# Layer 1's memory projections in quarters, placed in the head loop and in waits behind it

## What was changed

SyncE's slots of layer 1: unit 9 goes to `extra`, and every unit behind it moves one slot back in the order, so that it can be loaded one unit earlier. TensorE: the fourteen quarters of units 6 to 8 and of the first half of 9 are done by `memory_quarter(1, ...)`, namely 2, 2, 1, 2, 1, 2, 1, 0 in the eight iterations and three behind the loop; the last two quarters of unit 9 go by `late_quarter` into the norm ahead of the cross-attention and into its softmax. Behind the loop and in that norm 4 instead of 14 `keep_clock` matmuls are left. ScalarE reads units 6 and 7 in iterations 1 and 4 and units 8 and 9 behind the square root of the head norm; VectorE reads the two late quarters. `unit` is gone.

```diff
--- before.py
+++ after.py
@@ -360,7 +360,7 @@
             return col_unit(a["xa_wo"][L], u - 14, False)
 
         UNIT_SLOTS = ((0, 1, 2, 3, 4, 5, 1, 2, 3, None, 4, 5, 0, 1, 2, 3),
-                      (0, 1, 4, 5, 2, 3, 0, 1, 4, 5, 2, 3, 0, 1, 4, 5))
+                      (0, 1, 4, 5, 2, 3, 0, 1, 4, None, 5, 2, 3, 0, 1, 4))
         CONV_SLOT = 0
 
         def slot(L, u):
@@ -524,8 +524,10 @@
                         sp.wait_ge(taps_done, 1)
                     elif L == 0 and u >= SLOTS:
                         sp.wait_ge(proj_done, u - SLOTS + 2 if u < 9 else u - SLOTS + 1 if u < 12 else u - SLOTS)
+                    elif (L, u) == (1, 9):
+                        sp.wait_ge(y_done, NE - 1)
                     elif u >= SLOTS:
-                        sp.wait_ge(proj_done, L * PROJ + u - SLOTS + 1)
+                        sp.wait_ge(proj_done, L * PROJ + u - SLOTS + (u < 9))
                     elif L > 0:
                         continue
                     load_unit(L, u)
@@ -541,8 +543,7 @@
                 load_w2(L, 1)
                 sp.wait_ge(xo_done, 4 * (L + 1))
                 load_w13(L, 2)
-                if L == 0:
-                    sp.wait_ge(late_done, 2)
+                sp.wait_ge(late_done, 2 * (L + 1))
                 load_w2(L, 2)
                 for e in range(NE):
                     sp.wait_ge(w13_free, L * NE + e + 1)
@@ -813,8 +814,11 @@
 
                 if u < 8:
                     read_unit_T(1, u, kmem[:, 4 * (u - 6):4 * (u - 5), :])
+                elif u == 8:
+                    read_unit(1, u, vmem[:, :, 0:512])
                 else:
-                    read_unit(1, u, vmem[:, :, 512 * (u - 8):512 * (u - 7)])
+                    act.wait_ge(proj_done, PROJ + 10)
+                    own.inc(s.activation(vmem[:, 0, 512:1024], pair(PROJ + 9)[:, 0, :], ACT.Copy), proj_read_act)
 
             def mixer1():
                 act.wait_ge(t5_stored, 16)
@@ -839,8 +843,8 @@
                     act.wait_ge(dat_done, j + 1)
                     own.inc(s.activation(aTD[:, :, 0:i + 1, :], bank(6)[:, 0:2 * P * (i + 1)].rearrange(
                         "p (h a b) -> p h a b", h=2, b=P), ACT.Copy), dat_read)
-                    if j % 2 == 1 and j < DH - 1:
-                        read_memory(6 + j // 2)
+                    if j in (1, 4):
+                        read_memory(6 + j // 4)
                     act.wait_ge(do_done, j + 1)
                     own.inc(s.activation(od[:, i, 2 * hp * P:2 * (hp + 1) * P], bank(7)[:, 0:2 * P], ACT.Copy), do_read)
 
@@ -859,9 +863,10 @@
                 split(1, 10, 0)
                 act.wait_ge(do_read, DH)
                 own.inc(s.activation(odsq, od[:, :, :], ACT.Square), o_sq)
-                read_memory(9)
                 act.wait_ge(oms_ready, 2)
                 own.inc(s.activation(ort, oms, ACT.Sqrt), ort_ready)
+                read_memory(8)
+                read_memory(9)
                 for b in range(4):
                     act.wait_ge(ot_done, 2 + b)
                     turn_hi(bank(4 + b).rearrange("p (f t) -> p f t", f=2), b, sub)
@@ -1001,12 +1006,12 @@
                 step(v.reciprocal(rs, rt), rs_ready)
                 if n < N_FINAL:
                     step(v.tensor_scalar(dst[:, 1, :], src[:, 1, :], rs[:, 1:2], None, ALU.mult), xs_dve)
-                if n == N_XA0:
-                    read_late(0)
-
-            def read_late(i):
-
-                dve.wait_ge(late_done, i + 1)
+                if n in (N_XA0, N_XA1):
+                    read_late(n != N_XA0, 0)
+
+            def read_late(L, i):
+
+                dve.wait_ge(late_done, 2 * L + i + 1)
                 own.inc(v.tensor_copy(vmem[:, 1, 512 + i * S:512 + (i + 1) * S], bank(2 * i)[:, 0:S]), late_read)
 
             def turn_lo_part(L, t_, b, src, gain=None, waits=True):
@@ -1211,8 +1216,7 @@
                     step(v.reciprocal(xrc[:, 2 * c:2 * c + 2], xsum[:, 2 * c:2 * c + 2]))
                     own.inc(v.tensor_tensor(px[:, c, :, :], px[:, c, :, :],
                                             xrc[:, 2 * c:2 * c + 2].unsqueeze(2).to_broadcast([P, 2, M]), ALU.mult), xp_ready)
-                if L == 0:
-                    read_late(1)
+                read_late(L, 1)
                 for b_ in range(4):
                     turn_lo_part(L, T_XO, b_, bank(4 + b_))
                 add_unit(L, 14)
@@ -1428,8 +1432,8 @@
                 dst = norm_buffers(n)[1]
                 if n == N_MEM:
                     pe.wait_ge(lo_ready, 4)
-                if n == N_XA0:
-                    late_quarter(0)
+                if n in (N_XA0, N_XA1):
+                    late_quarter(n != N_XA0, 0)
                     keep_clock(4)
                 elif n > N_MEM:
                     keep_clock(14)
@@ -1470,40 +1474,20 @@
                                            stop=(k == KD - 1 and i == 2), skip_group_check=True)
                     ins.then_inc(piece_used if k < KD - 1 else proj_done, 1)
 
-            def unit(L, u, src, transposed, part=None):
-
-
-                pj = L * PROJ + u
-                if pj >= 2:
-                    wait_read(pe, *divmod(pj - 2, PROJ))
-                pe.wait_ge(landed[slot(L, u)], arrival(L, u))
-                w = ring[:, slot(L, u), :].rearrange("p (k n) -> p k n", k=KD)
-                dst = pair(pj)
-                if transposed:
-                    for f in range(4) if part is None else (2 * part, 2 * part + 1):
-                        for k in range(KD):
-                            ins = t.matmul(dst[:, f // 2, (f % 2) * S:(f % 2 + 1) * S], w[:, k, f * P:(f + 1) * P],
-                                           src[:, k, :], start=(k == 0), stop=(k == KD - 1))
+            def memory_quarter(L, u, q, dst=None):
+
+                s_, pj = slot(L, u), L * PROJ + u
+                w = (extra[:, :] if s_ is None else ring[:, s_, :]).rearrange("p (k n) -> p k n", k=KD)
+                wait_read(pe, *divmod(pj - 2, PROJ))
+                if s_ is None:
+                    pe.wait_ge(extra_in, 16 * (6 * L + 1))
                 else:
-                    for b in range(TB) if part is None else (part,):
-                        for k in range(KD):
-                            ins = t.matmul(dst[:, b, :], src[:, k, b * P:(b + 1) * P], w[:, k, :],
-                                           start=(k == 0), stop=(k == KD - 1))
-                if part != 0:
-                    ins.then_inc(proj_done, 1)
-
-            def memory_quarter(u, q, dst=None):
-
-                w, arrived = (extra[:, :], extra_in) if slot(0, u) is None else (ring[:, slot(0, u), :], landed[slot(0, u)])
-                w = w.rearrange("p (k n) -> p k n", k=KD)
-                wait_read(pe, 0, u - 2)
-                pe.wait_ge(arrived, 16 if slot(0, u) is None else arrival(0, u))
+                    pe.wait_ge(landed[s_], arrival(L, u))
+                o_ = pair(pj)[:, q // 2, (q % 2) * S:(q % 2 + 1) * S] if dst is None else dst
                 for k in range(KD):
                     if u < 8:
-                        ins = t.matmul(pair(u)[:, q // 2, (q % 2) * S:(q % 2 + 1) * S], w[:, k, q * P:(q + 1) * P],
-                                       memT[:, k, :], start=(k == 0), stop=(k == KD - 1))
+                        ins = t.matmul(o_, w[:, k, q * P:(q + 1) * P], memT[:, k, :], start=(k == 0), stop=(k == KD - 1))
                     else:
-                        o_ = pair(u)[:, q // 2, (q % 2) * S:(q % 2 + 1) * S] if dst is None else dst
                         ins = t.matmul(o_, memT[:, k, (q // 2) * P:(q // 2 + 1) * P], w[:, k, (q % 2) * S:(q % 2 + 1) * S],
                                        start=(k == 0), stop=(k == KD - 1))
                 if dst is not None:
@@ -1511,10 +1495,10 @@
                 elif (u, q) == (9, 1) or (u < 9 and q == 3):
                     ins.then_inc(proj_done, 1)
 
-            def late_quarter(i):
-
-                wait_read(pe, 0, (10, 13)[i])
-                memory_quarter(9, 2 + i, bank(2 * i)[:, 0:S])
+            def late_quarter(L, i):
+
+                wait_read(pe, L, (10, 13)[i])
+                memory_quarter(L, 9, 2 + i, bank(2 * i)[:, 0:S])
 
             def mixer0():
                 def level(lev):
@@ -1583,7 +1567,7 @@
                 def fill(n):
 
                     for _ in range(n):
-                        memory_quarter(*quarters.pop(0))
+                        memory_quarter(0, *quarters.pop(0))
 
                 for lev, n in enumerate((2, 1, 2, 1, 2, 1, 1)):
                     fill(n)
@@ -1641,13 +1625,19 @@
 
                 wait_read(pe, 1, 3)
                 pe.wait_ge(t5_ready, 1)
+                quarters = [(6 + i // 4, i % 4) for i in range(14)]
+
+                def fill(n):
+
+                    for _ in range(n):
+                        memory_quarter(1, *quarters.pop(0))
+
                 scores(0)
                 scores(1)
                 for j in range(DH):
```

(17 more changed lines are left out.)

## The program it belongs to

```python
def diff_attention(h, w_qkv, w_out, ...):              # layer 1's mixer, 8 heads, 2 softmax maps each
    q, k, v = jnp.split(h @ w_qkv, 3, axis=-1)
    ...
        s = einsum(q, k) * scale + bias
        p = softmax(where(rel >= 0, s, NEG_BIG))
        a = p[:, :, 0] - lam * p[:, :, 1]
        o = a @ v
    o = rms_norm(o, subln_g) * (1.0 - lam_init)
    return o.reshape(B, S, DA_HEADS * DA_VDIM) @ w_out

def memory_cross_attention(h, mem_n, wq, wkv, wo):
    q = (h @ wq).reshape(B, S, XA_HEADS, XA_HEAD_DIM)
    k, v = jnp.split(mem_n @ wkv, 2, axis=-1)          # does not depend on h
    s = einsum(q, k) * (XA_HEAD_DIM ** -0.5)
    return (softmax(s) @ v).reshape(B, S, D_MODEL) @ wo
# then a mixture of 16 experts, top 2
```

## The kernel as it stood

| | |
|---|---|
| time, median of 3 runs | 1078.42 us (1070.79 to 1080.13) |
| the profiled execution's own time | 1072.49 us |
| its span in the trace | 1070.7 us |
| TensorE matmuls busy | 976.7 us, 91% |
| VectorE, ScalarE, GpSimd busy | 349.9, 343.0, 307.4 us |
| chain that ended last | TensorE 73%, DMA 13%, VectorE 6%, ScalarE 4% |
| read from HBM | 275.62 MB |

### Profiler output for the unedited kernel

How to read it: one execution, slowest core, us unless ns; L and a number is a source line. 1 busy time by engine, 2 the same in 40 slices (tenths; PEclk the granted TensorE clock), 3 DMA queues, 4 the chain that set the end, 5 groups by cost and what they waited for, 6 DMA issues and landing times.

```text
span 1070.7 us, 15980 instructions
## 1 busy us (share of the span) xinstructions
PE 976.7 (91%) x6349; PEld 695.1 (65%) x6360; DVE 349.9 (33%) x721; ACT 343.0 (32%) x598; POOL 307.4 (29%) x293
## 2 busy tenths in 40 slices
PE   5999998999889999888799999899979997999994
PEld 4987887798665555455399785578856554455451
DVE  3251454303453333223400234332163332133134
ACT  5655314545511111101445433554531110011012
POOL 3875642755210000000197400464701000000000
PEclk9999999999989999999999999999989998999998
DMA  9994532430739999999986424244274999799740
GB/s 332 394 280 158 182 133 79 157 133 26 312 139 427 425 419 427 425 425 424 389 288 192 158 81 155 79 159 157 76 316 177 423 427 425 302 427 425 325 161 40
DMA packets 54677, 280.45 MB, mean 262 GB/s; under 512 B 2472, under 2 KB 3504, under 8 KB 38064
## 3 DMA queue, kind: packets, MB, share of 16 engines
q1 hardware_dynamic: 53088, 276.55, 65.9%
q10 hardware_dynamic: 1488, 2.48, 0.7%
HBM read 275.62 MB, written 1.06 MB: 258 GB/s over the span
## 4 chain that ended last, share of the span: by engine, by line
PE 73%; DMA 13%; DVE 6%; ACT 4%; issue 2%; SPq 1%; POOL 1%; DVEq 0%; ACTq 0%; POOLq 0%
PE ps L1469 22%; PE ps L1769 17%; DMA ring<-in_moe_w 12%; PE ps L1795 9%; PE ps L1485 3%; PE ps L1503 3%; PE ps L1490 3%; PE ps L1804 2%; PE ps L1714 1%; PE ps L1559 1%; PE ps L1698 1%; PE ps L1441 1%; PE ps L1753 1%; SPq L521 1%; PE ps L1541 1%
## 5 line engine op out<-in xcount | busy, mean ns | idle before, releaser
L654 POOL TENSOR_TENSOR arena_r<-ring,arena_r 128x512 fp32r<-128x512 f32 x112 | 145.5, 1309 | 189.8 <-ACT arena_r L704 183.7
L1769 PE MATMUL ps<-ring,arena 128*64 128x256 f32 x1536 | 180.1, 389 | 15.5 <-DMA ring<-in_moe_w 15.5
L1769 PEld LDWEIGHTS ps<-ring,arena 128*64 128x64 f32 x1536 | 111.8, 140 | 83.6 <-issue 35.0
L617 POOL COPY arena<-arena 128x256 f32 x64 | 24.0, 403 | 422.5 <-PE ps L1769 307.7
L654 POOL TENSOR_TENSOR vmem_r<-ring,kmem_r 128x512 fp32r<-128x512 f32 x80 | 106.6, 1348 | 77.8 <-ACT kmem_r L704 73.5
L1795 PE MATMUL ps<-ring,xs 128*64 128x512 f32 x384 | 89.4, 608 | 8.3 <-DVE xs L1328 4.5
L1342 DVE SCALAR_TENSOR_TENSOR hT_r<-ps,st,hT_r 64x512 fp32r<-64x512 f32 x64 | 48.0, 750 | 137.5 <-ACT hT_r L919 136.5
L704 ACT ACTIVATE arena_r<-ring 128x512 fp32r<-128x512 f32 x112 | 68.7, 631 | 64.3 <-PE ps L1469 64.3
L926 ACT ACTIVATE xs<-ps 128x256 f32<-128x256 f32 x32 | 12.3, 384 | 222.4 <-PE ps L1769 222.4
L1469 PE MATMUL ps<-arena_r,hT_r 128*128 128x512 f32 x256 | 69.7, 391 | 2.2 <-issue 2.2
L704 ACT ACTIVATE kmem_r<-ring 128x512 fp32r<-128x512 f32 x80 | 49.4, 629 | 57.0 <-PE ps L1469 56.8
(11 more groups left out here) (306 smaller groups left out, 1547.8 us busy)
## 6 DMA issues: line engine op xcount, KB each, us to landing
ring<-in_moe_w SPq DMA_DIRECT2D x66, 2048.0 KB, 18.1
spare<-in_moe_w SPq DMA_DIRECT2D x10, 2048.0 KB, 16.3
arena<-in_moe_w SPq DMA_DIRECT2D x10, 2048.0 KB, 20.8
extra<-in_moe_w SPq DMA_DIRECT2D x10, 2048.0 KB, 22.2
ring<-in_xa_wkv SPq DMA_DIRECT2D x7, 2048.0 KB, 11.7
ring<-in_even_w_in SPq DMA_DIRECT2D x6, 2048.0 KB, 20.5
ring<-in_odd_w_qkv SPq DMA_DIRECT2D x6, 2048.0 KB, 23.7
ring<-in_xa_wq SPq DMA_DIRECT2D x4, 2048.0 KB, 9.1
```

Source lines behind the costliest of these rows:

```text
L617: g_.tensor_copy(hsel[:, k, (e % 2) * CAP:(e % 2 + 1) * CAP], hd[:, k, bass.ds(at, CAP)]).then_inc(hsel_ready, 1)
L654: g_.tensor_tensor(lo, ring[:, slot(L, u), k * 512:(k + 1) * 512], hi.bitcast(F32), ALU.subtract).then_inc(piece_lo, 1)
L1769: ins = t.matmul(bank(to)[64 * c:64 * c + 64, r * S:(r + 1) * S], tokens[:, k, :], w[:, k, c, :], start=(k == 0), stop=(k == KD - 1))
```

## A guess before measuring

TensorE was taken to set the pace in layer 1's attention block. Terms of -9.2 us (loop), -0.95 us (behind it), 0 and +0.6 us (late quarters) were summed to -9.5 us: 1069 us, range 1060 to 1076.

## On the chip

New time over old: 0.9892, so faster.

| | before | after |
|---|---|---|
| time, median | 1079.09 us (4 runs, 1070.79 to 1080.13) | 1063.43 us (4 runs, 1062.32 to 1064.74) |
| the profiled execution's own time | 1072.49 us | 1062.32 us |
| its span | 1070.7 us | 1060.4 us |

The ratio is 0.9892, with a 95% interval from 0.9852 to 0.9932: 1.1% faster. The two medians lie 15.7 us apart, the two traces 10.3 us. Beside the experiments, 40 more runs of the kernel before gave 1067.60 to 1079.69 us with medians of 1074.44 (21 runs) and 1075.36 (19 runs), so the first four were high. Against these medians the changed kernel's is 11.0 to 11.9 us lower, though it rests on four runs only. The mean granted clock of TensorE was 0.980 and 0.978 in the two profiled executions, so the clock explains little of their 10.3 us. The gain is put at 10 to 12 us and not at 15.7; the interval of the ratio allows 7 to 16.

A forecast was written before the change was run, and what follows sets the result against it.

The forecast's parts named there:

- The loop: Layer 1's loop over the heads: eleven quarters instead of fourteen take off 10.4 us, less 1.2 us of new stalls: -9.2 us.
- The whole: Whole kernel: the forecast savings sum to -9.5 us and reach the end, giving 1069 us.
- within 1%: Whole kernel: the case that its time changes by no more than 1% either way, chance 0.58.
- The stretch behind the loop up to the head norm's transposes: Behind layer 1's head loop: norm chain falls from 12.3 to 11.2 us, TensorE's work takes 11.3 us: -0.95 us.
- The last two quarters: Around the cross-attention: the quarter before the query turn is free, the one in the softmax gap costs +0.6 us.
- That the saving reaches the end: Expert stage: TensorE's longest transfer wait, 28.5 us, shifts along because TensorE frees that queue's slots; -9.5 us kept.
- The way to the slower side: Two output units (22 us) run at half speed after a clock drop: about 1091 us; slower by over 1%, chance 0.03.

## Looking back

### Why the prediction was right, and where a term was off

The main cause of the measured 1.1%: three quarters of a memory unit (3.46 us of matmuls each) left layer 1's loop over the heads, whose length TensorE's own work sets, and went to places where TensorE had been waiting or running short matmuls that nobody reads. The loop fell from 67.24 to 58.28 us. With the three quarters put back into it, 50 short matmuls in their place behind it and the rest of the change kept, the loop took 67.37 us and the kernel 1073.48 us, within 0.1% of the kernel before; the changed kernel took 1063.43 us.

- The whole. The prediction was 1069 us, a gain of 9.5 us. Over the part that the change touches the traces show 9.63 us, over the whole span 10.3 us; the ratio 0.9892 stands for about 11.6 us. The measured 1063.43 us lie 5.6 us below the forecast time, mostly because that was counted from 1078.42 us, the median of three runs, while 40 later runs of the kernel before had medians of 1074.44 and 1075.36 us. The forecast gave "within 1%" the larger chance (0.58), and the ratio came out just beyond 1%, though its interval reaches over to within.
- The loop, -9.2 us forecast: three quarters at 3.46 us less 1.2 us of new waits. Measured -8.96 us, with 1.4 us of waits, most of it the one that was foreseen: 1.06 us of waiting for the last heads' scores.
- The stretch behind the loop up to the head norm's transposes, -0.95 us forecast: right in its sum (-1.06 us, 12.29 to 11.23), wrong in one of its two terms. The prediction counted 11.2 us for the norm's chain once ScalarE's 1.02 us read was out of it, and 11.3 us for TensorE's three quarters and four short matmuls. The second is right, 11.22 us. The norm's chain takes 9.8 to 9.9 us, because the 1.28 us table load left it with the read: it stood behind a read that waited for TensorE, and now runs beside VectorE's 2.29 us sum. In the kernel before with the square root moved ahead of the read and nothing else this stretch fell by 2.3 us, to 9.98. The sum held because TensorE, and not the norm, sets the stretch: the third quarter behind the loop costs 1.3 us there instead of the 3.46 us it cost in the loop. With the three quarters cut to an eighth the transposes started 9.96 us behind the loop.
- The last two quarters, moved into the norm ahead of the cross-attention and into its softmax, 0 and +0.6 us forecast: measured 0 and +0.52 us. The first replaces ten of fourteen short matmuls, 2.2 us and not the 3 us that the prediction counts, but with the 1.95 us of idling that is still more than its 3.46 us. With both directly behind the loop instead, the stretch there took 18.13 us and the kernel 1070.09 us, 6.7 us more than as changed.
- That the saving reaches the end, because the experts' transfers shift along with TensorE: right. From the first expert to TensorE's wait of some 28 us it is 68.95 us in both traces, and in eight traces whose first expert started between 801.0 and 813.1 us the transfer landed 96.7 to 97.5 us behind it. The remaining 0.7 us between 9.63 and 10.3 are two differences outside the change. The loop starts 1.67 us later: 0.72 us are there before layer 1's first projection, and 0.95 us come in its first units, where the granted clock was 0.83 instead of 1.00 between 530 and 540 us. With one line of layer 1's head norm changed, so the same program up to the loop, the loop started 3.9 us later than in the kernel before and that clock was 0.83 too; such shifts come without the change. The part behind the cross-attention is 2.34 us shorter: 0.97 us up to the first expert, 0.66 us in the wait for a transfer and 0.68 us between the two waits. Neither is ascribed to the change.
- The way to the slower side, a clock that drops with four short matmuls instead of fourteen: it didn't happen. The granted clock was 1.00 from 664.2 to 690 us, a stretch in which TensorE now idles only 0.43 us; it stayed at 1.00 as well with 50 short matmuls in place of the three quarters. It is no empty fear, though. With the three quarters behind the loop cut to an eighth TensorE idled 7.10 us, the clock was 0.50 (1.2 GHz) behind it and the transposes took 3.65 us instead of 1.75. And with the reads put ahead of the square root again, 4.13 us of idling were followed by transposes at 0.58 that took 3.27 us, and the kernel took 1070.92 us.
- The new slots, with the region for unit 9, gave no time by themselves: the kernel before with them alone took 1074.88 us beside 1074.44.

The full gain needs both the moved quarters and ScalarE's new order. The order alone gave 1071.43 us, beside 1075.36 for the kernel before. With the quarters moved but the reads ahead of the square root, the third quarter behind the loop delays the square root, the stretch takes 15.36 us and the kernel 1070.92 us.

### What to carry to other kernels

Where work must be done but not now, count it in the smallest pieces that the waits can hold, and take it out of the stretch whose length its own engine sets. Before filling a wait on one engine, look at which instruction of another engine stands in the chain that ends it: a read that needs the filler's result must come after the chain's next link, and a table load stuck behind such a read comes out of the chain with it. Compare kernels of this size stage by stage in the traces; the median of the first four runs of the kernel before lay 4 to 5 us above those of 21 and 19 more.

### What the runs showed of the hardware that was not expected

The same kernel's time goes with the granted clock. Over the 40 further runs of the kernel before the mean granted clock lay between 0.969 and 0.983, with a correlation of -0.90 to the time: 1067.60 us at 0.983, 1079.69 at 0.970. The traces show where it can differ with the program the same up to that place. Behind 1.80 us of idling the mixer's output units of layer 0 took 22.04 us in the trace of the kernel before, at 1.00, and 23.66 us in that of the kernel with one line of layer 1's head norm moved, with 0.78 over their first 7.7 us. With only the slots changed, sixteen transposes behind 2.39 us of idling took 3.41 us at 0.54 instead of 1.94 us at 1.00. A wait on TensorE may thus cost more than its length, but not in every run; the changed kernel has closed that wait, which may be why its gain by the ratio is a little above that of the traces. That is not shown.

The table load cost 1.28 us and no more: the square root began within 0.02 us of its end (677.93 + 1.28, start 679.22). The Trainium skill, page "ScalarE: Activation LUTs", section "What ACT_TABLE_LOAD costs", gives 1283 ns for the load, with which the traces agree, and about 1380 ns for a drain on top, which they don't show here. What they show besides is that the load doesn't wait for the square root's input: with the order changed it began 2.62 us ahead of the square root (668.49 and 671.11) and 0.02 us behind the end of ScalarE's instruction before it, and in the kernel before it stood 0.02 us behind the end of the read that had waited for TensorE (679.39 and 679.41).
